# A sharded hybrid decoder layer: squares after casts, a later gate step, gate weights fetched earlier, six filling slabs moved

## The chip, the cores and the metric

The kernel runs on all 8 cores of one Trainium2 chip. Every core computes 64 of the 512 tokens' outputs and shares nothing with the others, so each reads all the weights. The metric is the device time of the slowest core, in microseconds (us); a time with a median is over the runs shown. TensorE (PE) does matrix products, VectorE (DVE), ScalarE (ACT) and GpSimd (POOL) the rest, SyncE (SP) issues the loads. The engines run programs of their own and meet only at semaphores.

## The reference, cut to what matters

```
h = rms_norm(x, norm_g)                                  # x: 512 x 2048
q, k, v, g_attn, xr, g_lru, m_attn, m_lru = split(h @ w_in)
ya = moba_attention(rms_norm(q), rms_norm(k), v) * silu(g_attn)     # 8 heads of 128
xr = causal_depthwise_conv(xr)                                       # 4 taps
r, i = sigmoid(xr @ w_r + b_r), sigmoid(xr @ w_i + b_i)              # per block of 128
a = exp(-8 r softplus(-lam));  h_t = a h_(t-1) + sqrt(1 - a^2) (i xr)   # scan over tokens
yb = h * silu(g_lru)
merged = sigmoid(m_attn) * (ya @ w_up_attn) + sigmoid(m_lru) * (yb @ w_up_lru)
x = x + merged @ w_out
x = x + (p @ w_ple) * sigmoid(rms_norm(x) @ w_ple_gate + b)
```

All of it is float32. A core needs xr and k for every token before its last one (the scan and the attention look back), but the other projections only for its own 64.

## The kernel before, in words

**Slabs.** The weights come as 268 slabs of 128 x 1024 floats (512 KB), read once, in the order of the table `SLABS` that `make_schedule` writes; w is a slab's number in it, and also the number of the step behind it. There are four kinds. A *unit* is one head of xr (units 0 to 7) or of k (units 8 to 15), two slabs each, against all 512 tokens: the slab is split into a rounded half (`split_hi`, ACT) and its remainder (`split_lo`, DVE), and PE multiplies three products per block of 128, 24 matmuls per slab. A *group* slab multiplies the 64 own tokens only, two matmuls; groups are named gl, q, ml, ga, ma, ub, ua, out, ple, gate. *rows* slabs are x itself for the attention values, with 24 matmuls like a unit, and *v* slabs follow them. Between two unit slabs lie four or five group slabs as filling; `V_FILL` and `FILL_SLABS` tell how many filling slabs are kept for the v stage and for the time behind the last unit. Up to the last half of the last unit (`LAST_HALF`) 125 slabs go ahead; it is w = 125.

**Loads.** SP issues all loads from one loop, in the order of `LOADS`: x pieces (8, of two chunks each) and first slabs mixed, then slabs by w. Each goes to a slot, and SP waits at a load until what lay in its slot has been used: a group slab until PE has multiplied it, a unit slab until it is split, an x piece until it is split and squared. There are 13 slots at first, 3 more (`lru`) once yb is done, 8 more (`late`) once `LAST_HALF` is multiplied, then merged, x1g, own and soft (5 in all), and 10 to 12 more behind the last rows slab.

**The start.** ACT scales and rounds each x chunk (`x_hi`), DVE takes its remainder (`x_lo`), ACT squares the piece (`x_square`), DVE adds the squares (`x_add`); PE's first units go along behind the chunks. Then the step "rstd": PE sums the squares over partitions, ACT takes two roots, DVE two reciprocals, and every later take of a unit needs the result.

**The steps of a head of xr.** Behind slab w each engine does what `STEPS[w]` lists; `make_steps` places it by `CHAIN_US`, a planned time per head, and `when`, which turns a planned time into a step. For head n they are: `xr_take` (DVE: scale the bank, then four convolution taps), `xc_split` (ACT rounds xc into parts, POOL takes the remainder), `gates` (PE: six matmuls, which need POOL's remainder), `decay` (ACT: two sigmoids, exp, tanh, each pair behind a table load; it also fetches and rounds the next head's gate weights, and POOL multiplies i by xc), `lru_root` (DVE: two operations), `lru_sqrt` (ACT), `scan` (DVE: product, scan, copy, which sets h_kept). `decay` of the next head waits for h_kept. Splits of later unit slabs stand between these, ten slabs ahead of their use (`SPLIT_LEAD`). All of it is written out in order, and every engine waits at its own next instruction, whatever stands behind it.

**Behind the last unit** a softmax for the last pair of heads runs beside 20 filling slabs; its transposed probabilities (`probs_turn`, `probs_keep`) must be there when PE starts on the rows slabs.

## Time and profile before

| | us |
|---|---|
| median of 2 runs | 532.32 (531.43 to 533.21) |
| the profiled execution's own time | 531.39 |
| its span, core 3 (the slowest; the fastest is 518.3) | 529.8 |
| PE busy in it | 474.1 (89%) |
| DVE, ACT, POOL busy | 188.0, 184.8, 48.3 |
| bytes read from memory | 147.18 MB |

The span runs from a core's first to its last instruction. Busy time of matmuls overlaps, so PE's 89% is not PE at its peak; where PE stands still, the trace tells which engine or transfer released it. The DMA share is the mean busy share of the core's 16 DMA engines in a stretch: 1.00 means that there was always a transfer for them.

### The profile page before, as it was taken

How to read it: one execution, taken by the hardware profiler on the slowest of the kernel's cores; microseconds unless marked ns; L12 is line 12 of the kernel's file. 1: busy time of each engine (PE TensorE's matmuls, PEld its weight loads, DVE VectorE, ACT ScalarE, POOL GpSimd, SP SyncE). 2: the span in 40 equal slices, each digit the busy share in tenths (PEclk: the TensorE clock that was granted, in tenths of full speed). 3: DMA queues.
4: the chain of work that ended last, by engine and by line, in shares of the span. 5: the costliest groups of instructions: out<-in, count | busy, mean ns of one | idle time of the engine just before them, and what ended most of it. 6: DMA issues, size and time to landing. Idle time of an engine off the chain costs nothing.

```text
span 529.8 us, 6561 instructions; the slowest of 8 cores (518.3 to 529.8 us)
## 1 busy us (share of the span) xinstructions
PE 474.1 (89%) x2205; PEld 265.8 (50%) x2205; DVE 188.0 (35%) x213; ACT 184.8 (35%) x233; POOL 48.3 (9%) x65
## 2 busy tenths in 40 slices
PE   0899799995999899999999999999999998776764
PEld 0675456563566566565655654387777332111111
DVE  1893748376584624432522502612100110010011
ACT  2864269655666362242332213433211000011100
POOL 1640032121312120000000000000000000000000
PEclk9999999997999999999999999999999999999998
DMA  6999787774777569977677689999999999999993
GB/s 195 325 281 340 247 241 262 227 221 164 238 259 244 201 225 303 331 275 274 228 270 289 231 277 308 273 346 332 347 302 332 343 327 315 345 334 313 341 325 154
DMA packets 41952, 148.14 MB, mean 280 GB/s; under 512 B 4800, under 2 KB 5952, under 8 KB 41920
## 3 DMA queue, kind: packets, MB, share of 16 engines
q1 hardware_dynamic: 40912, 146.80, 83.7%
q10 hardware_dynamic: 1008, 0.92, 0.7%
q8 instruction: 19, 0.31, 0.3%
q14 instruction: 13, 0.11, 0.1%
HBM read 147.18 MB, written 0.52 MB: 279 GB/s over the span
## 4 chain that ended last, share of the span: by engine, by line
PE 52%; DMA 17%; SPq 12%; DVE 6%; ACT 5%; issue 5%; POOL 1%; DVEq 0%; ACTq 0%; POOLq 0%
PE bank L570 18%; SPq L467 12%; PE bank L560 7%; PE bank L561 6%; PE bank L562 6%; DMA stage<-w_slabs 5%; DMA ring_stages<-w_slabs 4%; DMA lru_stages<-w_slabs 3%; DMA stage<-xT 3%; PE bank L583 3%; PE bank L596 3%; DVE xc L971 3%; PE bank L585 3%; PE bank L584 3%; DMA w_gates<-w_gates_in 3%
## 5 line engine op out<-in xcount | busy, mean ns | idle before, releaser
L560 PE MATMUL bank<-act,w_hl 128*128 128x512 f32 x256 | 104.4, 408 | 15.5 <-DVE act L906 15.5
L561 PE MATMUL bank<-act,w_hl 128*128 128x512 f32 x256 | 100.8, 394 | 0.0
L562 PE MATMUL bank<-act,w_hl 128*128 128x512 f32 x256 | 100.8, 394 | 0.0
L570 PE MATMUL bank<-stage,x_own 128*64 128x512 f32 x396 | 93.2, 606 | 0.0
L560 PEld LDWEIGHTS bank<-act,w_hl 128*128 128x128 f32 x256 | 48.6, 190 | 48.0 <-issue 38.7
L898 DVE TENSOR_TENSOR w_hl<-stage,w_hl 128x1024 fp32r<-128x1024 f32 x34 | 42.9, 1266 | 69.1 <-ACT w_hl L734 69.0
L562 PEld LDWEIGHTS bank<-act,w_hl 128*128 128x128 f32 x256 | 48.6, 190 | 10.7
L561 PEld LDWEIGHTS bank<-act,w_hl 128*128 128x128 f32 x256 | 48.8, 190 | 9.2
L570 PEld LDWEIGHTS bank<-stage,x_own 128*64 128x64 f32 x396 | 26.0, 138 | 50.8 <-issue 50.8
L734 ACT CAST w_hl<-stage 128x1024 fp32r<-128x1024 f32 x34 | 35.3, 1042 | 34.1 <-DMA stage<-w_slabs 26.4
L971 DVE SCALAR_TENSOR_TENSOR xc<-xr_pad,cols,xc 128x512 f32<-128x512 f32 x32 | 27.8, 869 | 3.9 <-DVE xr_pad L962 1.4
L583 PE MATMUL bank<-probsT_hi,w_hl 128*128 128x512 f32 x64 | 25.7, 402 | 0.0
L585 PE MATMUL bank<-probsT_hi,w_hl 128*128 128x512 f32 x64 | 25.0, 390 | 0.0
L584 PE MATMUL bank<-probsT_lo,w_hl 128*128 128x512 f32 x64 | 24.9, 390 | 0.0
L884 ACT ACTIVATE px<-bank,cols 128x512 f32<-128x512 f32 x16 | 10.9, 686 | 34.0 <-PE bank L585 34.0
L847 ACT ACTIVATE k_area<-k_area 128x512 f32<-128x512 f32 x8 | 5.0, 631 | 49.3 <-DVE k_area L1057 49.3
L1057 DVE TENSOR_TENSOR k_area<-bank,rstd 128x512 f32<-128x512 f32 x8 | 5.5, 690 | 42.9 <-PE bank L562 42.9
L827 ACT ACT_TABLE_LOAD x8 | 10.3, 1283 | 17.5 <-PE bank L680 12.4
L678 PE MATMUL bank<-parts,wg_hi 128*128 128x512 f32 x16 | 7.3, 454 | 10.1 <-POOL parts L536 10.1
L536 POOL TENSOR_TENSOR parts<-xc,parts 128x512 fp32r<-128x512 f32 x8 | 12.9, 1617 | 35.3 <-ACT parts L821 35.3
L583 PEld LDWEIGHTS bank<-probsT_hi,w_hl 128*128 128x128 f32 x64 | 12.0, 188 | 8.0 <-issue 5.7
L540 POOL TENSOR_TENSOR scratch<-scratch,xc 128x512 f32<-128x512 f32 x8 | 10.6, 1325 | 57.1 <-ACT scratch L828 57.1
(208 smaller groups left out, 518.9 us busy)
## 6 DMA issues: line engine op xcount, KB each, us to landing
stage<-w_slabs SPq DMA_DIRECT2D x173, 512.0 KB, 7.8
late_stages<-w_slabs SPq DMA_DIRECT2D x29, 512.0 KB, 18.6
lru_stages<-w_slabs SPq DMA_DIRECT2D x22, 512.0 KB, 8.1
ring_stages<-w_slabs SPq DMA_DIRECT2D x12, 512.0 KB, 19.1
stage<-xT SPq DMA_DIRECT2D x8, 512.0 KB, 14.9
probs_stages<-w_slabs SPq DMA_DIRECT2D x8, 512.0 KB, 19.4
soft_stages<-w_slabs SPq DMA_DIRECT2D x6, 512.0 KB, 19.8
px_stages<-w_slabs SPq DMA_DIRECT2D x4, 512.0 KB, 18.9
```

What stands on the lines that cost most here:

```text
L467: sy.dma_start(slot(i), src).then_inc(loaded[SLOT[i]], 16)
L560: pe.matmul(dst, hi, act[:, k, 0, :], start=k == 0, stop=False)
L561: pe.matmul(dst, hi, act[:, k, 1, :], start=False, stop=False)
L562: mm = pe.matmul(dst, lo, act[:, k, 0, :], start=False, stop=k == KC - 1)
L570: mm = pe.matmul(dst[a * OWN:(a + 1) * OWN, :], own, slab[:, a * SEQ:(a + 1) * SEQ], start=k == 0, stop=last)
L583: pe.matmul(dst, w_hi[:, split, part], probsT_hi[:, t, :], start=t == 0, stop=False)
L584: pe.matmul(dst, w_hi[:, split, part], probsT_lo[:, t, :], start=False, stop=False)
L585: mm = pe.matmul(dst, w_lo[:, split, part], probsT_hi[:, t, :], start=False, stop=t == TT - 1)
L596: mm = pe.matmul(v_acc[a * OWN:(a + 1) * OWN, i * P:(i + 1) * P], px[:, k % 4, i * P + a * OWN:i * P + (a + 1) * OWN], slab[:, h * P:(h + ...
L734: sc.copy(w_hi[:, at % SPLITS, :], slot(LOAD_OF["w", w])).then_inc(w_hi_ready, 1)
L898: dve.tensor_tensor(w_lo[:, at % SPLITS, :], slot(LOAD_OF["w", w]), w_hi[:, at % SPLITS, :].bitcast(F32), ALU.subtract).then_inc(w_split, 1)
L971: dve.scalar_tensor_tensor(out=xc, in0=xr_pad[:, k + 1:k + 1 + SEQ], scalar=tap, in1=xc, op0=ALU.mult, op1=ALU.add).then_inc(conv_done, 1)
```

## The change

- ACT's squares of x move behind the casts: two behind the fourth x piece, six behind all eight. DVE's adds move with them. x chunks are announced to PE one by one, not in pieces of two.
- The step rstd moves from behind slab 3 to behind slab 6, with the first gate weights' remainder on POOL; the splits of slabs 7 and 12 follow slabs 2 and 6, so that rstd stands ahead of the split of slab 12 (`FIRST_LEAD`).
- `gates`, `decay`, `lru_root`, `lru_sqrt` and `scan` of each head come 3 us later in the plan.
- The DMA of the next head's gate weights is issued in `xc_split`, not in `decay`.
- `V_FILL` is 0: six group slabs that lay between the v slabs now lie among the units, so `LAST_HALF` is w = 131, and the rows start at w = 157, not 151.

```diff
--- before.py
+++ after.py
@@ -36,6 +36,7 @@
 SLAB = 1024
 SPLITS = 3
 SPLIT_LEAD = 10
+FIRST_LEAD = 6
 HALF = SLAB // P
 PAIR = SLAB // SEQ
 QUAD = HEADS // 2
@@ -61,7 +62,7 @@
 CHUNKS = {"q": KC, "gl": KC, "ga": KC, "ml": KC, "ma": KC, "ub": HEADS, "ua": HEADS, "ple": PC, "out": KC, "gate": KC}
 
 FILL_SLABS = 16
-V_FILL = 6
+V_FILL = 0
 LAST_FILL = 3
 
 
@@ -115,8 +116,6 @@
 
 SPLIT_SLABS = [w for w in range(NW) if SLABS[w][0] in ("unit", "rows")]
 SPLIT_NO = {w: i for i, w in enumerate(SPLIT_SLABS)}
-SPLIT_FOR = {max(SPLIT_SLABS[i - SPLITS], SPLIT_SLABS[i] - SPLIT_LEAD): SPLIT_SLABS[i]
-             for i in range(4, len(SPLIT_SLABS))}
 
 
 XT_SLABS = KC // PAIR
@@ -145,10 +144,14 @@
     return next(w for w in range(NW) if DONE_US[w] >= us - 0.6)
 
 
+SPLIT_FOR = {max(2, SPLIT_SLABS[i - SPLITS], SPLIT_SLABS[i] - (FIRST_LEAD if i < 7 else SPLIT_LEAD)): SPLIT_SLABS[i]
+             for i in range(4, len(SPLIT_SLABS))}
+
+
 CHAIN_US = [DONE_US[3] + 7]
 for head in range(1, HEADS):
     CHAIN_US.append(max(DONE_US[UNIT_END[head]], CHAIN_US[-1] + 14))
-YB_AT = when(CHAIN_US[-1] + 24)
+YB_AT = when(CHAIN_US[-1] + 12+15)
 SOFT_AT = later(LAST_UNIT, 16)
 AREAS = [("stage", STAGES, None, None), ("lru", 3, YB_AT, None), ("late", 8, LAST_HALF, None),
          ("merged", 1, LAST_UNIT, GROUP_END[GROUP_OF["ua", 0]]), ("x1g", 1, LAST_UNIT, GROUP_END[GROUP_OF["out", 0]]),
@@ -191,18 +194,18 @@
     def at(w, name, arg=0):
         steps[w].append((name, arg))
 
-    at(3, "rstd")
+    at(6, "rstd")
     for u, (kind, h) in enumerate(UNITS):
         e = UNIT_END[u]
         if kind == "xr":
             us = CHAIN_US[u]
             at(when(us), "xr_take", u)
             at(when(us + 4), "xc_split", u)
-            at(when(us + 9), "gates", u)
-            at(when(us + 10), "decay", u)
-            at(when(us + 16.5), "lru_root", u)
-            at(when(us + 18.5), "lru_sqrt", u)
-            at(when(us + 20), "scan", u)
+            at(when(us + 12), "gates", u)
+            at(when(us + 12+1), "decay", u)
+            at(when(us + 12+7.5), "lru_root", u)
+            at(when(us + 12+9.5), "lru_sqrt", u)
+            at(when(us + 12+11), "scan", u)
         else:
             n = u - HEADS
             at(e, "k_take", n)
@@ -458,7 +461,7 @@
                     if before == "w":
                         wait_freed(sy, m)
                     else:
-                        sy.wait_ge(x_split, m + 1)
+                        sy.wait_ge(x_split, PAIR * (m + 1))
                         sy.wait_ge(x_squared, m + 1)
                 if what == "x":
                     src = xT[n]
@@ -528,10 +531,10 @@
 
             for w in range(len(STEPS)):
                 for name, n in STEPS[w]:
+                    if name == "rstd":
+                        wg_rest(0)
                     if name == "xc_split":
 
-                        if n == 0:
-                            wg_rest(0)
                         pool.wait_ge(xc_hi_ready, n + 1)
                         pool.tensor_tensor(xc_lo, xc2[:, n % 2, :], xc_hi.bitcast(F32), ALU.subtract).then_inc(xc_split, 1)
                     if name == "decay":
@@ -556,7 +559,7 @@
                     hi = w_hi[:, split, c * P:(c + 1) * P]
                     lo = w_lo[:, split, c * P:(c + 1) * P]
                     if first:
-                        pe.wait_ge(x_split, k // PAIR + 1)
+                        pe.wait_ge(x_split, k + 1)
                     pe.matmul(dst, hi, act[:, k, 0, :], start=k == 0, stop=False)
                     pe.matmul(dst, hi, act[:, k, 1, :], start=False, stop=False)
                     mm = pe.matmul(dst, lo, act[:, k, 0, :], start=False, stop=k == KC - 1)
@@ -763,16 +766,17 @@
             split_hi(0)
             x_hi(0)
             split_hi(1)
-            for i in range(1, XT_SLABS):
-                if i == XT_SLABS // 2:
-                    split_hi(2)
-                if i == XT_SLABS // 2 + 1:
-                    split_hi(3)
+            for i in range(1, XT_SLABS // 2):
                 x_hi(i)
-                if i >= 2:
-                    x_square(i - 2)
-            x_square(XT_SLABS - 2)
-            x_square(XT_SLABS - 1)
+            split_hi(2)
+            x_square(0)
+            x_square(1)
+            x_hi(XT_SLABS // 2)
+            split_hi(3)
+            for i in range(XT_SLABS // 2 + 1, XT_SLABS):
+                x_hi(i)
+            for i in range(2, XT_SLABS):
+                x_square(i)
             for w in range(len(STEPS)):
                 for name, n in STEPS[w]:
                     if name == "rstd":
@@ -819,6 +823,9 @@
                             sc.wait_ge(gates_done, n)
                         sc.wait_ge(conv_done, CONV * (n + 1))
                         sc.copy(xc_hi, xc2[:, n % 2, :]).then_inc(xc_hi_ready, 1)
+                        if n + 1 < HEADS:
+                            sc.wait_ge(wg_split, n + 1)
+                            sc.dma_start(w_gates[:, :], w_gates_in[n + 1]).then_inc(gates_loaded, 16)
                     if name == "decay":
                         sc.wait_ge(gates_done, n + 1)
                         if n >= 1:
@@ -826,9 +833,6 @@
                         b = [cols[:, c0 + n:c0 + n + 1] for c0 in (C_BR, C_BI)]
                         sc.activation(r_s, pk_r[:, :], ACT.Sigmoid, bias=b[0]).then_inc(r_ready, 1)
                         sc.activation(i_s, kb_i[:, :], ACT.Sigmoid, bias=b[1]).then_inc(i_ready, 1)
-                        if n + 1 < HEADS:
-                            sc.wait_ge(wg_split, n + 1)
-                            sc.dma_start(w_gates[:, :], w_gates_in[n + 1]).then_inc(gates_loaded, 16)
                         sc.wait_ge(r_ready, n + 1)
                         sc.wait_ge(decay_ready, 1)
                         sc.activation(a_s, r_s, ACT.Exp, scale=decay_neg[:, n:n + 1]).then_inc(a_ready, 1)
@@ -903,10 +907,10 @@
                 for c in range(PAIR):
                     k = i * PAIR + c
                     dve.wait_ge(x_hi_ready, k + 1)
-                    ins = dve.scalar_tensor_tensor(out=act[:, k, 1, :], in0=slot(n)[:, c * SEQ:(c + 1) * SEQ],
-                                                   scalar=cols[:, C_NORM + k:C_NORM + k + 1],
-                                                   in1=act[:, k, 0, :].bitcast(F32), op0=ALU.mult, op1=ALU.subtract)
-                ins.then_inc(x_split, 1)
+                    dve.scalar_tensor_tensor(out=act[:, k, 1, :], in0=slot(n)[:, c * SEQ:(c + 1) * SEQ],
+                                             scalar=cols[:, C_NORM + k:C_NORM + k + 1],
+                                             in1=act[:, k, 0, :].bitcast(F32), op0=ALU.mult, op1=ALU.subtract)\
+                        .then_inc(x_split, 1)
 
             def x_add(i):
                 dve.wait_ge(x_squared, i + 1)
@@ -929,22 +933,22 @@
             split_lo(0)
             x_lo(0)
             split_lo(1)
+            x_lo(1)
             dve.wait_ge(lam_den, 1)
             dve.reciprocal(mag, den).then_inc(lam_inv, 1)
             dve.tensor_tensor(qk_gain[:, :], cols[:, C_QG:C_QG + 1], cols[:, C_KG:C_KG + 1], ALU.mult).then_inc(gain_ready, 1)
-            for i in range(1, XT_SLABS):
+            for i in range(2, XT_SLABS):
                 if i == XT_SLABS // 2:
                     split_lo(2)
+                    x_add(1)
                 if i == XT_SLABS // 2 + 1:
                     split_lo(3)
                 x_lo(i)
-                if i in (3, 4, 5):
-                    x_add(i - 2)
-            dve.wait_ge(x_split, XT_SLABS)
+            dve.wait_ge(x_split, KC)
             dve.wait_ge(x_hi_ready, KC)
             dve.tensor_tensor(x_own[:, :, :], act[:, :, 0, OWN0:SEQ].bitcast(F32),
                               act[:, :, 1, OWN0:SEQ].bitcast(F32), ALU.add).then_inc(x_own_ready, 1)
-            for i in range(4, XT_SLABS):
+            for i in range(2, XT_SLABS):
                 x_add(i)
             for w in range(len(STEPS)):
                 for name, n in STEPS[w]:
```

**How the order moves, ScalarE, from the decay of head 5 to the xc rounding of head 7.** L734/L737 is a slab's split, L821/L825 xc_split, L842/L846 lru_sqrt, L827 to L835 and L834 to L839 decay, L751/L754 the rounding of gate weights, L803 the take of group ml. Before:

```order
L751 CAST wg_hi<-w_gates 128x256
L757 ACTIVATE xc<-valid,cols 128x512
L734 CAST w_hl<-stage 128x1024
L821 CAST parts<-xc 128x512
L842 ACTIVATE scratch<-scratch,tiny 128x512
L827 ACTIVATE scratch<-bank,cols 128x512
L828 ACTIVATE scratch<-bank,cols 128x512
L831 DMA w_gates<-w_gates_in 128x256
L834 ACTIVATE scratch<-scratch,decay_neg 128x512
L835 ACTIVATE scratch<-scratch,decay_pos 128x512
```

And with the change, on to head 7:

```order
L737 CAST w_hl<-stage 128x1024
L825 CAST parts<-xc 128x512
L828 DMA w_gates<-w_gates_in 128x256
L737 CAST w_hl<-stage 128x1024
L846 ACTIVATE scratch<-scratch,tiny 128x512
L834 ACTIVATE scratch<-bank,cols 128x512
L835 ACTIVATE scratch<-bank,cols 128x512
L838 ACTIVATE scratch<-scratch,decay_neg 128x512
L839 ACTIVATE scratch<-scratch,decay_pos 128x512
L754 CAST wg_hi<-w_gates 128x256
L737 CAST w_hl<-stage 128x1024
L846 ACTIVATE scratch<-scratch,tiny 128x512
```

A second split now stands between xc_split of head 6 and the root of head 5, and the DMA has moved up. Behind the last of these rows stands the take of ml (L803), and then xc_split of head 7; before, that take stood behind xc_split of head 7. On VectorE the remainders of both splits stand ahead of head 5's lru_root.

**TensorE, the gates of head 7.** L562/L565 ends a unit slab's blocks, L570/L573 is group slabs (two rows a slab), L678 to L683 the gates. Before:

```order
L562 MATMUL bank<-act,w_hl 128x512
L678 MATMUL bank<-parts,wg_hi 128x512
L679 MATMUL bank<-parts,wg_hi 128x512
L680 MATMUL bank<-parts,wg_lo 128x512
L678 MATMUL bank<-parts,wg_hi 128x512
```

With the change:

```order
L565 MATMUL bank<-act,w_hl 128x512
L573 MATMUL bank<-stage,x_own 64x512 x8
L681 MATMUL bank<-parts,wg_hi 128x512
L682 MATMUL bank<-parts,wg_hi 128x512
L683 MATMUL bank<-parts,wg_lo 128x512
```

Four group slabs moved in between unit slab and gates; in all, 69 slabs stand ahead of them and not 63, the six more being group slabs.

**ScalarE, the end of the softmax.** L858/L862 is the last exp, L734/L737 the splits of rows slabs, L874/L878 the copy of the last transposed probabilities. Before:

```order
L858 ACTIVATE s_own,exp_sum<-s_own,neg_max 128x512
L734 CAST w_hl<-stage 128x1024 x2
L799 ACTIVATE ma<-bank,rstd_tok 128x512
L874 CAST probsT_hi<-bank 128x4x128
L734 CAST w_hl<-x1g_stage 128x1024
```

With the change:

```order
L862 ACTIVATE s_own,exp_sum<-s_own,neg_max 128x512
L737 CAST w_hl<-stage 128x1024 x2
L737 CAST w_hl<-merged_stage 128x1024
L878 CAST probsT_hi<-bank 128x4x128
```

The third rows slab's split has moved ahead of the copy.

## Rows read from the trace of the kernel before

**Rows 1.** TensorE's waits, core 3: engine, line, releaser: total, times, longest
```profile
PE bank L560 <- DVE act L906: 15.5, 3, 14.6
PE bank L678 <- POOL parts L536: 10.1, 3, 5.5
```

**Rows 2.** windows of core 3: window, busy of each engine, PEclk, DMA share, GB/s
```profile
65.00:183.00 118.00, 110.61 (x469) 68.12 (x469) 72.75 (x85) 74.24 (x92) 26.87 (x21) 0.97 0.71 231
...
128.00:134.00 6.00, 5.82 (x16) 2.85 (x18) 5.06 (x7) 2.79 (x5) 0.09 (x1) 0.56 0.07 22
...
320.00:520.00 200.00, 176.21 (x945) 83.56 (x944) 29.11 (x34) 35.27 (x49) 0.00 (x0) 1.00 1.00 328
```

**Rows 3.** timeline, SyncE's issues and the last slab: start, duration, engine, line
```profile
312.64 4.50 SPq L467 DMA_DIRECT2D late_stages<-w_slabs  x8
...
522.92 1.08 PE L570 MATMUL bank<-lru_stages,x1g 128*64 128x512 f32 x4 [0.18 <-DMA lru_stages<-w_slabs]
```

**Rows 4.** the page's DMA issues: count, KB each, median us to landing
```profile
late_stages<-w_slabs SPq DMA_DIRECT2D x29, 512.0 KB, 18.6
```

**Rows 5.** timeline, TensorE: waits (in brackets) and four group slabs (171.02)
```profile
32.25 0.47 PE L560 MATMUL bank<-act,w_hl 128*128 128x512 f32 x1 [0.63 <-DVE act L906]
...
63.42 0.47 PE L678 MATMUL bank<-parts,wg_hi 128*128 128x512 f32 x1 [2.67 <-POOL parts L536]
...
113.30 3.22 PE L570 MATMUL bank<-stage,x_own 128*64 128x512 f32 x14
...
128.18 0.76 PE L678 MATMUL bank<-parts,wg_hi 128*128 128x512 f32 x1 [5.52 <-POOL parts L536]
...
171.02 3.65 PE L570 MATMUL bank<-stage,x_own 128*64 128x512 f32 x16
...
182.20 0.47 PE L678 MATMUL bank<-parts,wg_hi 128*128 128x512 f32 x1 [1.86 <-POOL parts L536]
```

**Rows 6.** chain of waits, two v slabs of two rounds: start, us, what
```profile
355.52 1.90 PE bank L596 x32
363.94 1.90 PE bank L596 x32
```

**Rows 7.** timeline, ScalarE, heads 4 to 7 and the rows stage
```profile
123.52 0.41 ACT L751 CAST wg_hi<-w_gates 128x256 fp32r<-128x256 f32 x1 [3.01 <-DMA w_gates<-w_gates_in]
...
131.21 1.28 ACT L827 ACT_TABLE_LOAD   x1 [3.18 <-PE bank L680]
...
151.38 1.28 ACT L827 ACT_TABLE_LOAD   x1 [3.95 <-PE bank L680]
...
164.23 1.28 ACT L827 ACT_TABLE_LOAD   x1 [2.57 <-DVE y_own L985]
...
169.64 1.05 ACT L734 CAST w_hl<-stage 128x1024 fp32r<-128x1024 f32 x1
...
177.59 1.28 ACT L842 ACT_TABLE_LOAD   x1 [6.90 <-DVE scratch L977]
...
179.52 0.61 ACT L821 CAST parts<-xc 128x512 fp32r<-128x512 f32 x1
...
347.54 1.05 ACT L734 CAST w_hl<-x1g_stage 128x1024 fp32r<-128x1024 f32 x1 [4.71 <-DMA x1g_stage<-x_rows]
```

**Rows 8.** timeline, VectorE, the start and heads 5 to 7
```profile
13.03 1.41 DVE L906 SCALAR_TENSOR_TENSOR act<-stage,cols,act 128x512 fp32r<-128x512 f32 x2 [3.48 <-ACT act L742]
...
161.83 0.69 DVE L982 TENSOR_TENSOR scratch<-scratch 128x512 f32<-128x512 f32 x1
...
163.95 0.20 DVE L985 COPY y_own<-scratch 128x64 f32<-128x64 f32 x1
...
170.79 1.22 DVE L898 TENSOR_TENSOR w_hl<-stage,w_hl 128x1024 fp32r<-128x1024 f32 x1 [6.65 <-ACT w_hl L734]
...
176.03 0.68 DVE L976 TENSOR_TENSOR scratch<-scratch 128x512 f32<-128x512 f32 x1
```

**Rows 9.** timeline, GpSimd, the xc remainder of head 7
```profile
180.27 1.68 POOL L536 TENSOR_TENSOR parts<-xc,parts 128x512 fp32r<-128x512 f32 x1 [9.65 <-ACT parts L821]
```


## The prediction

> **What bounds the kernel now.** The views were read in this order: TensorE's waits, windows, timelines. TensorE's waits before the tail are two: for the first x chunks, 15.5 us, and for POOL's remainder of xc ahead of the gates, 10.1 us in three [rows 1]. The windows say where time counts. Between 65 and 183 us the DMA engines are 0.71 busy: TensorE sets the pace, for slots come free only as it multiplies. From 320 to 520 us their share is 1.00 at 328 GB/s [rows 2]: the transfers set it, 524,288 bytes / 328 GB/s = 1.60 us a slab. The switch lies where the eight late slots open: SyncE issues into them at 312.64, right when slab 125 is multiplied, and the last slab is waited for until 522.92 [rows 3]. Call the first moment T; behind it come slabs 142 to 267, 126 of them, in one stream. From T to the end of the span are 529.8 - 312.6 = 217.2 us. A microsecond saved on TensorE before T is saved at the end; one saved behind T is not, unless the stream runs dry.
>
> **The change part by part.** The sum is made against the profiled run's 529.8 us of span, 531.39 in all (1.6 around it), 0.9 under the median of the two.
>
> *Six filling slabs moved.* Four group slabs take 3.65 us [rows 5], 0.91 each, so T comes 6 x 0.91 = 5.5 us later; but the stream behind T is six slabs shorter, 6 x 1.60 = 9.6. Net 4.1 us gained, if the stream stays full.
>
> *Start.* TensorE begins at 14.59, when DVE's second remainder of the pair (13.03, 1.41 us for two [rows 8]) is done; with one announcement per chunk it begins after the first, 0.7 earlier. The other two waits for x chunks are 15.5 - 14.6 = 0.9 [rows 1]; one of them, 0.63 at 32.25 [rows 5], comes of the squares between the casts. Together 1.6 us. The squares lie on ACT beside DMA-bound loading and free slots a few microseconds later; transfers are queued deep there, so this costs nothing, and if it did, the rstd step would be late next.
>
> *Root ahead of the split.* The wait at head 0's gates is 2.67 us [rows 5]. ACT no longer waits for slab 12's transfer before it takes the root, which brings the first xc forward by several microseconds, and the gates follow later. 2.7 gained.
>
> *Gates later, weights earlier.* Head 4's gates waited 5.52 us, head 7's 1.86 [rows 5]. In the first ACT had stood 3.01 for the gate weights' DMA [rows 7]; issued in xc_split it has some 6 us more. Behind that wait the granted clock is 0.56 from 128 to 134 [rows 2], so of 6 us some 2.6 are lost to the lower level, 1.2 GHz. All of it goes at head 4.
>
> But this doesn't add up freely, for the steps of the heads are themselves a chain, and TensorE, no longer held, runs into it at head 7. A lap goes from the start of one decay to the next. Its pieces: decay to the next split 5.4 us (164.23 to 169.64), 0.7 more where the bias of a later head is laid (an estimate from one ACT operation of this size); the xc rounding 0.6; a split 1.0 on ACT [rows 7] and 1.2 for the remainder; the root pair 1.5 (176.03 to 177.59) and ACT's square root with its table 1.9 (177.59 to 179.52); the scan 2.3 (161.83 to the copy's end at 164.15) [rows 7, 8]. A plain lap is 6.1 + 0.6 + 1.0 + 1.2 + 1.5 + 1.9 + 2.3 = 14.6, with four handovers of about 0.1: 15.0 us. In the changed order:
> - head 3's decay to head 4's: 15.0 and 2 for q's norm, which ACT and DVE pass between them: 17.
> - head 4's to 5's: 15.
> - head 5's to 6's: 16, for a second split stands ahead of the root.
> - head 6's decay to head 7's xc remainder: 5.4, split 1.0, remainder 1.2, take and convolution 4.1 (from 1.15 behind 170.79 to 176.03), root 1.5, square root 1.9, then the take of ml, now ahead, with a table and an operation like the square root's 1.9, rounding 0.6, POOL 1.7 [rows 7 to 9]; with handovers 19.5.
>
> That is 67.5 us from head 3's gates. They end at 113.3 before [rows 5], and with the change at 113.3 + 1.8 (two more group slabs ahead) - 1.6 - 2.7 = 110.8. So head 7's remainder is there at 178.3. TensorE's own work between the two was 182.2 - 113.3 less the waits 5.5 and 1.9 and the clock's 2.6: 58.9; four more group slabs make it 62.5, so it arrives at 173.3 and waits 5 us. Measured against before: the same gates began at 182.2; with 5.5 us of added slabs that is 187.7, and now 178.3: 9.4 gained. After a wait of this size the clock fell once [rows 2, 5]; I take the same 2.6 loss again. 6.8 remain, which hold the start, head 0, 4 and 7.
>
> Here a page is weighed. The row shows the lower level behind 5.52 us of standing; behind 1.86 us the matmul's time, 0.47, is as at 32.25 behind 0.63 [rows 5]. The Trainium skill, page "TensorE: Matmul & The Clock Gate", Part 1, has the throttled state as the default that activity lifts, so any idle stretch long enough brings it back. The trace agrees; by that rule the 2.6 stand as in the sum, and had the clock stayed up the result would be 519.9.
>
> *Behind T.* The third rows slab's split now stands ahead of the copy of the last probabilities. That cast stood 4.71 us for its transfer and began at 347.54, 34.9 behind T [rows 3, 7]; the order of loads behind T is the same, so the copy comes after 36. TensorE's first two v slabs of the rows stage start at 355.52 [rows 6], behind two rows slabs of about 5.65 us each (8.4 a round less three short slabs), so it reached the rows near 344.2, 31.6 behind T. It will stand there some 6 us, with the copy, its remainder and a split's remainder ahead. It has slabs ahead of the transfers, and 29 slots are open; but without the filling slabs a round of the rows stage, 8.4 us for four slabs (355.52 to 363.94) [rows 6], becomes 7.5 for three, where the stream needs 3 x 1.6 = 4.8, so slots fill. The last rows find few transfers in flight. Bounded by 0 (the queue never empties) and 6 (the whole wait turns into an idle stream); I take 2, nearer to 0, for a load lands 18.6 us behind its issue [rows 4], which is about 12 transfers issued ahead.
>
> Sum: 4.1 + 6.8 - 2 = 8.9. 529.8 - 8.9 = 520.9, with 1.6: **522.5 us**. About 2% is what a measurement here can tell from no change; this is 1.7 to 1.8% down. The fastest core is 11.5 us ahead in span and must have fewer of these waits; it gains less, and the cores come together.
>
> **Rivals.**
> - *The chain keeps up.* Laps shorter by 1.3 us each and TensorE never stands at head 7: 5 + 2.6 more, 514.9. For it: one lap before took 12.9 us (151.38 to 164.23) [rows 7]. Against: the order behind head 6 is longer by a take.
> - *The rows stall reaches the transfers.* The full 6 us instead of 2: 526.5. For it: the copy behind a DMA wait is certain by the order. Against: the depth of the queue.
> - *The waits don't go.* Gates wait elsewhere on other engines as much as now and only the slab trade is left: 531.4 - 4.1 + 2 = 529.3. For it: planned times have not matched the trace.
> - *The chain loses: slower than before.* With more handovers of blocked engines each lap is as long as the longest before, 20.2 us between heads 4 and 5 (131.21 to 151.38) [rows 7], three laps are 60 instead of 48: 12 us more standing at head 7, 534.5. It decides from laps of 19 us on, where 9 us are lost and the gain is gone. For it: splits that wait for a slab, roots behind splits. Against: that long lap held the 5.52 us wait itself.
>
> **How the numbers follow.** Forecast 0.42 (own range 518 to 527), chain keeps up 0.20, stream runs dry 0.13, waits stay 0.15, chain loses 0.10. Memory rate differs a little among cores, 2 us either way. The range runs from 512.5 under the second case to 530 over the fourth, and leaves out most of the last and the edges. Faster by over 2% means under 521.7: the second case and about two fifths of the first, 0.38. Slower by over 2%, above 543, needs the last at double price: 0.04. Within: 0.58.
>
> **What would show it.** TensorE's waits: no 2.67 at head 0, none above 1 us at heads 1 to 6, one of about 5 at head 7, with the clock down behind it; the start at 13.9. The late slots open at about 311.3 on core 3 (312.6 + 5.5 - 6.8) and all cores lie within a few us. The DMA share from there to the end 1.00 but for a dip before the last rows slab; a wait of about 6 us at the first rows slab. It would be wrong if waits at head 7 are near 0 or over 12, or if the share falls below 0.95 in the tail.

## The result, and the profile after

The change takes the kernel from 531.9 to **525.0 us** (medians of 8 and 9 runs on one chip); the ratio is 0.987, interval 0.9855 to 0.9888. That is faster, clear of the interval, and by less than 2%. Run again later beside other kernels on another chip it was 523.25 against 528.3, ratio 0.991 (0.988 to 0.994). In some executions pairs of cores hold a granted clock of 0.81 for 100 us and more, which mostly adds some 20 us; ratios leave these out, and where a kernel showed nothing else the text says so.

The cores' spans in the profiled execution, the slowest and the fastest of them:

```profile
core 0: 524.7 us, clock 0.984
...
core 3: 517.2 us, clock 0.991
...
core 5: 523.8 us, clock 0.982
```

Before, core 3 was the slowest, with 529.8. Now it is the fastest: 12.6 us gone, almost twice what the kernel gained. TensorE's waits on core 0, the slowest now (waited for: us in total, times, longest):

```profile
core 0 of [0, 1, 2, 3, 4, 5, 6, 7], span 524.7 us
...
PE bank L563 <- DVE act L910: 12.0, 1, 12.0
PE bank L681 <- POOL parts L539: 6.6, 2, 6.1
...
PE bank L586 <- DVE probsT_lo L1080: 3.9, 1, 3.9
...
PE bank L614 <- DVE tok L1007: 2.7, 1, 2.7
```

The first line answers to L560's in [rows 1], which is core 3's: 12.0 for 15.5 (core 3 has 12.0 now as well). The second is the gates' wait: two instead of three, and the long one is now at head 7. L586 is the first rows slab, L614 the turn of gl, where nothing waited before. TensorE on core 3 at head 7's gates (start, us, line, idle before in brackets):

```profile
169.73 3.17 PE L573 MATMUL bank<-stage,x_own 128*64 128x512 f32 x14
179.08 0.76 PE L681 MATMUL bank<-parts,wg_hi 128*128 128x512 f32 x1 [6.17 <-POOL parts L539]
179.64 0.63 PE L682 MATMUL bank<-parts,wg_hi 128*128 128x512 f32 x1
...
183.48 0.63 PE L564 MATMUL bank<-act,w_hl 128*128 128x512 f32 x1
...
184.19 0.40 PE L563 MATMUL bank<-act,w_hl 128*128 128x512 f32 x1
```

It stands 6.17 us, then a matmul takes 0.63 instead of 0.40 until 183.9: the lower clock, as behind the 5.52 of [rows 5]. What it waits for ends here (ACT's take of ml and rounding, then POOL's remainder):

```profile
176.18 0.69 ACT L803 ACTIVATE ml<-bank,rstd_tok 128x512 f32<-128x512 f32 x1
176.77 0.61 ACT L825 CAST parts<-xc 128x512 fp32r<-128x512 f32 x1
...
177.52 1.31 POOL L539 TENSOR_TENSOR parts<-xc,parts 128x512 fp32r<-128x512 f32 x1 [11.64 <-ACT parts L825]
```

The remainder is there at 178.8; forecast was 178.3. And the stages on core 3 (TensorE, weight loads, DVE, ACT, POOL busy; granted clock, DMA share, GB/s):

```profile
65.00:183.00 118.00, 109.80 (x464) 66.13 (x463) 74.92 (x87) 74.10 (x93) 26.64 (x21) 0.98 0.76 250
172.00:183.00 11.00, 4.83 (x15) 3.16 (x12) 4.29 (x5) 6.30 (x8) 1.31 (x1) 0.73 0.61 235
...
320.00:500.00 180.00, 161.54 (x896) 80.85 (x894) 29.04 (x34) 35.25 (x49) 0.00 (x0) 1.00 1.00 330
...
320.00:520.00 200.00, 170.17 (x928) 82.67 (x926) 31.17 (x37) 35.88 (x50) 0.00 (x0) 0.99 0.95 314
```

Set against [rows 2], TensorE is still the bound of the head stage (DMA 0.76). The last row has 0.95 because this core is done inside it: up to 500 us the share is 1.00, and the last slab is over at 511.5. The ends of the stream on this core, SyncE's issue into the late slots and the last slab on TensorE:

```profile
311.35 5.21 SPq L470 DMA_DIRECT2D late_stages<-w_slabs  x8
...
510.37 1.08 PE L573 MATMUL bank<-stage,x1g 128*64 128x512 f32 x4 [0.19 <-DMA stage<-w_slabs]
```

**Two numbers carry the rest.** T is the end of the first half slab of the last unit on TensorE, where the late slots open; E - T is the time from there to the end of the last slab. Means over the eight cores of one profiled execution each, with the spread of T:

| kernel | T | T by core | E - T | slabs behind T |
|---|---|---|---|---|
| before | 307.6 | 302.4 to 314.8 | 210.7 | 142 |
| change | 313.6 | 311.0 to 317.2 | 201.8 | 136 |

So the mean core gained 2.9 us (8.9 behind T less 6.0 ahead of it), and the kernel, whose time is its slowest core's, 6.9 in the medians (5.1 between these two executions). The rest came from cores drawing together.

The 6.0 ahead of T are what six more slabs cost, and nothing was won against them on the mean core: its waits at the gates are 7.0 us in sum before and 6.7 with the change, and 1.9 at the turn of gl are new. Core 3 had 10.1 before, so it shows a gain there that the mean core doesn't have.

### The profile page after: what moved, and what is told of

It reads as the page before. It is cut to its first block, busy times and chain, and to the rows that moved or that the text cites. A ratio compares the mean times of both kernels' runs of the same rounds, so it can differ in the third digit from the quotient of the medians.

```text
span 524.7 us, 6560 instructions; the slowest of 8 cores (517.2 to 524.7 us)
## 1 busy us (share of the span) xinstructions
PE 473.8 (90%) x2205; PEld 269.0 (51%) x2205; DVE 188.7 (36%) x213; ACT 183.5 (35%) x232; POOL 51.5 (10%) x65
## 4 chain that ended last, share of the span: by engine, by line
PE 61%; DMA 10%; SPq 9%; DVE 7%; ACT 7%; issue 5%; POOL 0%; ACTq 0%; DVEq 0%; POOLq 0%
PE bank L573 20%; PE bank L563 9%; SPq L470 9%; PE bank L564 8%; PE bank L565 8%; DMA stage<-w_slabs 5%; PE bank L586 3%; DMA merged_stage<-x_rows 3%; PE bank L588 3%; PE bank L587 3%; PE bank L599 3%; DVE xc L975 2%; DMA stage<-xT 2%; ACT w_hl L737 1%; DVE scratch L987 1%
## 5 line engine op out<-in xcount | busy, mean ns | idle before, releaser
L565 PE MATMUL bank<-act,w_hl 128*128 128x512 f32 x256 | 100.8, 394 | 0.0
L573 PE MATMUL bank<-stage,x_own 128*64 128x512 f32 x412 | 97.2, 606 | 0.0
L902 DVE TENSOR_TENSOR w_hl<-stage,w_hl 128x1024 fp32r<-128x1024 f32 x33 | 41.4, 1258 | 69.2 <-ACT w_hl L737 69.0
L565 PEld LDWEIGHTS bank<-act,w_hl 128*128 128x128 f32 x256 | 48.8, 191 | 10.7
L573 PEld LDWEIGHTS bank<-stage,x_own 128*64 128x64 f32 x412 | 26.9, 138 | 51.8 <-issue 51.8
L737 ACT CAST w_hl<-stage 128x1024 fp32r<-128x1024 f32 x33 | 34.3, 1042 | 40.3 <-DMA stage<-w_slabs 34.0
L586 PE MATMUL bank<-probsT_hi,w_hl 128*128 128x512 f32 x64 | 26.4, 413 | 3.9 <-DVE probsT_lo L1080 3.9
L588 PE MATMUL bank<-probsT_hi,w_hl 128*128 128x512 f32 x64 | 25.6, 400 | 0.0
L1065 DVE RECIPROCAL s_own<-s_own 128x512 f32<-128x512 f32 x4 | 13.4, 3353 | 14.5 <-ACT s_own L858 14.5
L586 PEld LDWEIGHTS bank<-probsT_hi,w_hl 128*128 128x128 f32 x64 | 12.4, 194 | 8.3 <-issue 5.8
L1045 DVE SCALAR_TENSOR_TENSOR tok<-bank,x_rstd,gate_bias 128x512 f32<-128x512 f32 x2 | 1.5, 750 | 40.9 <-PE bank L573 40.9
```

The lines of the kernel that those rows point to most:

```text
L565: mm = pe.matmul(dst, lo, act[:, k, 0, :], start=False, stop=k == KC - 1)
L573: mm = pe.matmul(dst[a * OWN:(a + 1) * OWN, :], own, slab[:, a * SEQ:(a + 1) * SEQ], start=k == 0, stop=last)
L586: pe.matmul(dst, w_hi[:, split, part], probsT_hi[:, t, :], start=t == 0, stop=False)
L588: mm = pe.matmul(dst, w_lo[:, split, part], probsT_hi[:, t, :], start=False, stop=t == TT - 1)
L737: sc.copy(w_hi[:, at % SPLITS, :], slot(LOAD_OF["w", w])).then_inc(w_hi_ready, 1)
L902: dve.tensor_tensor(w_lo[:, at % SPLITS, :], slot(LOAD_OF["w", w]), w_hi[:, at % SPLITS, :].bitcast(F32), ALU.subtract).then_inc(w_split, 1)
```

## Experiments

All times are medians in us. "Before" differs by chip (525.5 to 528.3 in the three groups below), so times are compared within a group. T and E - T are of one profiled execution of each kernel, E - T as a mean over cores; the same kernel, the change, had 201.8 in one and 200.5 in the other.

### First group: parts of the change

**Slabs alone**, in the kernel before:

```
-V_FILL = 6
+V_FILL = 0
```

> The kernel before with V_FILL = 0 alone: six group slabs stand ahead of the last unit, nothing else is changed. Theory A (the end is T, the moment at which the late slots open, plus one stream of transfers): T comes 5.5 us later, the stream is six slabs shorter (9.6 us), so the median falls by 4.1 us, to about 527.8, ratio 0.992, if the new spacing of the units leaves the gate waits near 10 us. Theory B (filling slabs in the v stage are hidden there, and moving them only delays T): the median rises by up to 5.5 us, ratio 1.010.

Measured 560.0, ratio 1.054 (1.044 to 1.064); all four executions had cores held at 0.81, so the ratio has the hold in it. Cores 0 and 1 of the profiled one were not, and still took 541.5 and 540.3. TensorE's waits on core 0:

```profile
PE bank L678 <- POOL parts L536: 22.3, 6, 7.9
PE bank L560 <- DVE act L906: 11.8, 2, 11.1
```

E - T was 200.2, so the stream behind T shrank as forecast, while T on these two cores stood at 336.2 and 334.5. The six slabs are 5.5 us of work ahead of T, and T came 27 to 29 us later than the kernel before's 307.6 (on another chip). The rest is longer waits, 22.3 us on core 0 for 6.3 before, and the lower clock behind them: the gates' places, 9 planned us behind the take, now fall where the remainder isn't ready, at six heads. With these places the trade of slabs loses more than it brings.

**The change with its slabs put back:**

```
-V_FILL = 0
+V_FILL = 6
```

> The changed kernel with V_FILL = 6 again, all else as changed. Theory A: it loses the 4.1 us of the slab trade, so it stands at about 529, ratio to the kernel before 0.995. Theory B: the trade was worth nothing and it stays at 525 or falls below. The rival on waits: four slabs fewer ahead of head 7's gates make TensorE stand about 3.5 us longer there (about 9.5 instead of 6.1), which moves nothing at the end since the remainder of xc comes when the chain of heads allows.

Every execution had one or more pairs of cores at the 0.81 clock (545.7 median), so no ratio is given. The granted clock (last column but two) on cores 3 and 4 of one execution:

```profile
core 3: us, PE busy (x), PEclk, DMA share, GB/s
140.00:180.00 40.00, 36.57 (x159) 1.00 0.77 229
180.00:220.00 40.00, 40.00 (x174) 1.00 0.87 287
```

```profile
core 4: us, PE busy (x), PEclk, DMA share, GB/s
140.00:180.00 40.00, 38.16 (x144) 0.81 0.70 222
180.00:220.00 40.00, 40.00 (x149) 0.81 0.75 244
```

The six undisturbed cores span 517.4 to 522.9, T from 303.8 to 305.8. It is repeated below.

**The gate weights' load back in the decay step.**

```
 ... (at "xc_split")
-                        if n + 1 < HEADS:
-                            sc.wait_ge(wg_split, n + 1)
-                            sc.dma_start(w_gates[:, :], w_gates_in[n + 1]).then_inc(gates_loaded, 16)
 ... (at "decay", behind the second sigmoid)
+                        if n + 1 < HEADS:
+                            sc.wait_ge(wg_split, n + 1)
+                            sc.dma_start(w_gates[:, :], w_gates_in[n + 1]).then_inc(gates_loaded, 16)
```

> The changed kernel with the gate weights' DMA issued in decay again. Theory A (laps of the heads' chain decide from head 3 on, and the DMA lands 4 to 8 us behind its issue while the decay step takes 5.1 us to the rounding): every lap in which it lands late is longer by up to 3 us, four laps some 5 us, ratio 0.997 and a wait of ScalarE for w_gates again. Theory B (the DMA lands in time in most laps): same as the changed kernel within 1 us, ratio 0.987.

Measured 522.6 us against 525.6 before, ratio 0.995 (0.992 to 0.998). A smaller gain than the change's own 0.987 and 0.991, but those are from other chips; the third group has the pair on one chip. The trace shows what the load does: ScalarE waits for the gate weights again (2.9 to 7.1 us in sum by core), and TensorE then waits 1.2 to 5.4 us at head 6's gates on seven cores, where the change has 0.5. On core 0:

```profile
PE bank L681 <- POOL parts L539: 9.5, 2, 5.4
```

```profile
152.74 0.40 ACT L754 CAST wg_hi<-w_gates 128x256 fp32r<-128x256 f32 x1 [3.77 <-DMA w_gates<-w_gates_in]
```

**The gates back at 9 planned us behind the take**, and the later steps with them:

```
-at(when(us + 12), "gates", u)
+at(when(us + 9), "gates", u)
-at(when(us + 12+1), "decay", u)
+at(when(us + 10), "decay", u)
 ... (lru_root at 16.5, lru_sqrt at 18.5, scan at 20)
-YB_AT = when(CHAIN_US[-1] + 12+15)
+YB_AT = when(CHAIN_US[-1] + 24)
```

> The changed kernel with gates, decay, root, square root and scan planned at 9, 10, 16.5, 18.5 and 20 us again. Theory A (ScalarE and VectorE set the laps, and TensorE waits for them wherever its gates stand): the waits move from head 7 to earlier heads, their sum grows by some microseconds, but T moves by under 2 us: ratio 0.985 to 0.992. Theory B (the three microseconds were what took the waits away): waits of 2 to 5 us at several heads, T 5 us or more later, ratio 0.997 or above.

561.0, and the 0.81 clock on some cores in every execution. Core 7 of the profiled one, not held there, took 531.3. TensorE's waits for the gates on it:

```profile
PE bank L681 <- POOL parts L539: 19.9, 5, 6.4
```

Five waits and 19.9 us, where the change has two and 6.7. By the order of the kernel, a gates step that comes too early doesn't only wait: TensorE's next unit slab, which the next head needs, is behind it, so the chain it waits for gets later as well.

### Second group: the change, its slabs, its two waits

**The change again** (no edit).

> The change itself once more, beside the other three on one chip, so that they can be set against it and not only against the kernel before. Both theories: 525 us, 0.987 of the kernel before; last-unit half slab 131 done at 311 to 317 us by core, and the end 202 us behind it.

523.25 (5 runs), T 311.7 on average (309.5 to 313.6), E - T 200.5, mean span over the five executions 518.0. Beside it on this chip the kernel before has a mean span of 521.2 (14 executions). So the mean core gained 3.2 us and the slowest 5.2 (526.8 to 521.6 on average): the first result again, from many executions.

**Its slabs put back, again** (`V_FILL = 6` for `0`, as above).

> The change with its six filling slabs put back among the v slabs (V_FILL = 6); start, root and heads as in the change. My theory: the change's gain is the waits that it takes out ahead of the last unit, and the slabs are worth little by themselves, since the 5.5 us of filling slabs bring the PE to head 7's gates before its chain is there. So the PE is at the last unit's half slab at about 304.5 us on every core (the undisturbed cores of the earlier run show 304 to 306), the end 209 us behind it: cores 513 to 517 us, a time of 518 to 520, at least as fast as the change. Rival, the prediction's own term for the slabs (-4.1 us): 4 us slower than the change, 529. Rival, the change's gain is all slabs: as slow as the kernel before, 532.

Eight of eleven executions had the 0.81 clock. The other three took 524.2, 524.8 and 526.1, in the median 1.5 us above the change, 3.5 below the kernel before (ratio 0.994, 0.989 to 0.999). On the four undisturbed cores of the profiled execution T was 305.4 on average and E - T 210.2. Against the change's 311.7 and 200.5 the slabs cost 6.3 us ahead of T and save 9.7 behind it. The forecast had 5.5 and 9.6, so the term is right in kind; 2.8 of its 4.1 show in the mean span (520.8 and 518.0) and 1.5 in the time, which is the slowest core's. The slabs also move the waits: with them back TensorE waits 3.2 us at head 3's gates and 0.7 at head 5's, and not at all at head 7's, where the change waits 6.2. So the 6.3 is not slab work alone. My theory for this run (at least as fast as the change) was wrong.

It also tells the rest of the change apart. Start, root, load and gates together, without the slabs, leave the mean span about as it was (520.8 in three executions for 521.2 before) and take 3.3 us off the slowest core (523.5 for 526.8, means over executions).

**The third rows slab's split behind the last copy of probabilities.**

```
+SPLIT_FOR[next(w for w in range(ROWS_AT[0] - 4, NW) if w not in SPLIT_FOR)] = SPLIT_FOR.pop(
+    next(w for w in SPLIT_FOR if SPLIT_FOR[w] == ROWS_AT[2]))
```

> The change with the split of the third rows slab moved from before the last probs_keep to behind it, on the two engines that make it; nothing else. Takes away the 2.2 to 3.9 us that the PE waits for probsT_lo at the first rows slab (and the 3 or so of lower clock behind it). My theory: behind the last unit the stream of slabs sets the end (DMA share 1.00), so the wait goes and the time stays within 1 us of the change, 525. Rival, the prediction's price for this wait: 2 us faster, 523. Rival, the wait held up the stream through the slots that it keeps: 4 us or more faster, 521 or less.

The wait at the first rows slab is gone on every core (1.8 to 5.0 us by core in the run of the change beside it). The time went from 523.25 to 521.9, the mean span only from 518.0 to 517.7. E - T went from 200.5 to 199.3, which is no more than the change differs from itself (201.8 and 200.5). So these microseconds of TensorE bring back between nothing and 1.3, less than the price of 2.

**Head 7's gates and what follows them 9 planned us later.**

```
             us = CHAIN_US[u]
+            late = 9 if u == HEADS - 1 else 0
-            at(when(us + 12), "gates", u)          (and decay, roots, scan)
+            at(when(us + late + 12), "gates", u)
-YB_AT = when(CHAIN_US[-1] + 12+15)
+YB_AT = when(CHAIN_US[-1] + 9 + 12+15)
```

The gates then stand four slabs later (behind w = 72, not 68), and the three `lru` slots open five slabs later.

> The change with head 7's gates, decay, roots and scan, and the stage that waits for them, placed 9 planned us later (the gates 4 slabs later, behind the half slab of the first k unit); heads 0 to 6 as they were. Takes away the PE's 6.1 us wait at head 7's gates and the lower clock behind it (together 9 to 10 us by the gap at slab 69). My theory: what the PE saves ahead of the last unit comes out at the end one to one: half slab 131 done some 7 us earlier, about 306, and the time 518. Rival, the chain of head 7 only hands its wait on, to the first scores: a wait of 4 us or more there, and a time within 2 us of the change. Rival, the stream runs dry: the PE arrives 7 us earlier and waits for the loads of the last stage, so that the end moves under 3 us, 522 or more.

**513.6**, ratio 0.973 (0.971 to 0.976): 9.7 us under the change. TensorE's waits on core 3, and the cores:

```profile
PE bank L587 <- DVE probsT_lo L1081: 2.8, 1, 2.8
...
PE bank L682 <- POOL parts L540: 0.5, 1, 0.5
```

```profile
core 2: 512.0 us, clock 0.992
...
core 6: 506.8 us, clock 0.993
```

T fell to 303.1 with a spread of 301.8 to 304.1, and E - T is 200.5, the same number as in the change. Of the 8.6 us at T, 6.2 are the wait, the same on all eight cores; the rest is the lower clock behind it (0.63 us a matmul for 0.40, for some 5 us). What is saved ahead of T arrives at the end: the mean span fell by 8.3 (518.0 to 509.7). The rest of the 9.7 is spread that closed.

### Third group: what is left

**Both moves.**

> The change with both moves that took time off it: head 7's steps 9 planned us later and the third rows slab's split behind the last probs_keep. If the stream alone sets the end behind the last unit, the second move adds what it added alone (523.25 to 521.9 us), so 512 us. Rival: with the PE earlier by head 7's wait, the tail has less slack, the rows wait (4.3 and 5.2 us on two cores in the run of head 7 alone) costs more, and taking it away gives 3 us or more: 510.5 or less. Rival: the two overlap and it stays at 513.6.

512.8 on this chip, ratio 0.976 (0.972 to 0.979), where head 7's move alone had 0.973 on the other. T 303.2, E - T 200.2. The rows wait, 2.3 to 6.2 us by core with head 7's move alone, is gone, and E - T is about what it was there, 200.5. Across two chips anything under 2 us stays open.

**And four more slabs ahead** (`FILL_SLABS = 12`, the third rows slab's split one slab earlier).

> The same with four more group slabs ahead of the last unit (FILL_SLABS 12 for 16). The prediction's trade by itself, now where the heads' chain is covered: four slabs give the PE 3.6 us before the last unit and take 4 x 1.61 = 6.4 us from the stream behind it, so 2.8 us faster than the run with both moves, 509. Rival, the trade is used up, since the slab stages are full ahead of the last unit and the PE now waits for probabilities that had 16 slabs of cover and have 12: no gain or 1 to 3 us slower, 512 to 515.

**509.9**, ratio 0.971 (0.968 to 0.975), 2.9 us under both moves where 2.8 was worked out; the mean span fell by 2.2 (509.1 to 506.9). T rose by 3.3 to 306.5, E - T fell by 5.6 to 194.6. TensorE waits at the first rows slab again, 1.7 us on every core, and it costs nothing that could be seen. On core 0 (columns as in the stage rows above):

```profile
65.00:183.00 118.00, 116.51 (x502) 69.89 (x500) 76.20 (x87) 72.36 (x91) 26.48 (x20) 1.00 0.84 259
320.00:500.00 180.00, 160.33 (x889) 79.94 (x885) 27.64 (x32) 32.92 (x47) 0.00 (x0) 1.00 0.99 324
```

TensorE is busy 116.5 of 118 us in the heads' stretch, for 109.8 on core 3 of the change, and the transfers 0.99 of the tail. Both moves alone already have the 116.5: it comes of head 7's move, not of the slabs. This is the best version found, 15.6 us below the kernel before beside it. The cores lie within 1.7 us.

**The start alone** (the kernel before with the start part of the change).

> The kernel before with the start part of the change alone (squares behind casts, root at slab 6, first splits 6 ahead, split semaphores by chunk, first gate weights' remainder at the root's step); slabs, weights' load and head offsets as before. My theory, from slab 12's end, 59.2 us on average before and 56.1 in the change: 3 us less ahead of the heads on every core, of which the end keeps what the waits at heads 4 to 7 do not eat: 1 to 3 us faster than the kernel before. The prediction's terms for this part: 1.6 for the start and 2.7 for head 0's gates, 4.3 faster. Rival, the waits at the gates of heads 3 to 7 take all of it: within 1 us of before.

524.4 against 525.5, ratio 0.998 (0.995 to 1.002), and the mean span is not lower (519.3 for 518.6). Slab 12 ends at 56.6 on average, 2.1 us ahead of the kernel before's (58.7, profiled on another chip; the expectation's 59.2 and 56.1 are 58.7 and 56.3 in the traces). The heads eat it: the wait at head 0's gates is gone, and yet the gates' waits sum to 6.9 us on the mean core, for 7.0 before. Core 2:

```profile
109.11 0.47 PE L681 MATMUL bank<-parts,wg_hi 128*128 128x512 f32 x1 [1.72 <-POOL parts L539]
...
124.81 0.76 PE L681 MATMUL bank<-parts,wg_hi 128*128 128x512 f32 x1 [4.80 <-POOL parts L539]
...
179.09 0.47 PE L681 MATMUL bank<-parts,wg_hi 128*128 128x512 f32 x1 [2.32 <-POOL parts L539]
```

Core 3 of the same execution had 1.6 in the second place and 1.6 in the third. With the gates where they were, the chain of heads decides when TensorE goes on, core by core, and an earlier start is paid back as waiting. This run has the slabs of the kernel before on the chip of both moves, and its E - T is 207.7, for 200.2 there: the six slabs save 7.5 us behind T on this chip, where they saved 8.9 and 9.7 on the others.

**Both moves, with the gate weights' load late.**

> The run with both moves, but the load of the next head's gate weights back in the decay step. Tells what the earlier load is worth where no other wait hides it. My theory: the planned laps of the chain have 3 us of room at the gates with the 12 us offset, so little: 0 to 2 us slower than with both moves. Rival, the prediction's view that the load stood in the lap of every head from 3 on: the waits come back at the gates of heads 6 and 7 (PE for the weights' remainder, 3 us or more in sum, and the lower clock behind them), 3 to 6 us slower.

514.4 for 512.8, 1.6 us slower, inside the 0 to 2 us of the theory. A wait of 0.9 to 3.1 us at head 6's gates comes back on five of the eight cores, as on core 1:

```profile
154.04 0.47 PE L684 MATMUL bank<-parts,wg_hi 128*128 128x512 f32 x1 [1.95 <-POOL parts L542]
```

So the earlier load is worth some 1.6 us where nothing else covers it (5 runs each, 511.8 to 513.7 and 512.8 to 516.2).

## Why the prediction was right, and where not

The range held 525.0, though 525.0 lies nearer to the 526.5 of a rival (the rows stall reaches the transfers) than to the 522.5 of the forecast; E - T decides against that rival. By its steps:

- **T and the tail.** Right, and it bears everything after. E - T, as a mean over cores, lies between 199.3 and 201.8 in all nine profiled executions with 136 slabs behind T, whatever was done ahead of it.
- **Slabs, -4.1.** Right in parts (+6.3 and -9.7 measured for +5.5 and -9.6, though on other chips 8.9 and 7.5 were saved behind T), too large in the time: 1.5. Where the heads are covered, four slabs gave 2.9 in the time and 2.2 in the mean span, about the 0.7 a slab that was priced. That a mean saving is the kernel's saving was not right.
- **Start and head 0, 1.6 + 2.7.** TensorE began at 10.26 on core 3, where 13.9 was forecast, and at 13.5 on core 1, the latest; it varies by core as before, and the mean moved from 12.3 to 11.5. Slab 12 ended 2.4 us earlier on average and the wait at head 0's gates is gone. The forecast put these savings into the chain of heads instead of adding them up, and the start alone shows why: it is worth 1.1 us by itself, within the noise.
- **The chain of heads, on core 3.** By the forecast: remainder of head 7 at 178.3, wait 5, clock 2.6, T near 311.3. Measured: 178.8, 6.17, about 2.2, and 311.3. No wait above 1 us was forecast at heads 1 to 6, and the gates' second wait is 0.5. Two misses cancel in this: head 3's gates ended at 109.3, 1.5 ahead of the forecast 110.8, and from there to the remainder it took 69.5 us, not 67.5. The laps were 17.5, 15.9, 16.7 and 19.3 us for 17, 15, 16 and 19.5. That the place where TensorE meets the chain came out to a microsecond is partly luck.
- **The missed wait.** The turn of gl now stands 1.0 to 2.7 us for its product, 1.5 on core 3 and 2.7 on cores 0 and 5, the slowest two. DVE's part of it comes late, on core 0 (DVE, then TensorE, in order of time):

```profile
87.63 0.75 DVE L1007 SCALAR_TENSOR_TENSOR tok<-bank,rstd_tok,tok 128x512 f32<-128x512 f32 x1 [1.99 <-ACT tok L800]
```

```profile
88.63 1.09 PE L614 MATMUL bank<-ident,tok 128*128 128x128 f32 x4 [2.69 <-DVE tok L1007]
```

  The walk through the laps began at head 3's gates, so a step of another kind at head 2 was out of it. In the change's second profile six of eight cores show 1.0 here, so its cost, too, is a matter of single cores. On cores 0, 2 and 5 the lower clock follows it for some 3 us. Core 0, the row from 88 us on (busy, granted clock, DMA share, GB/s):

```profile
88.00:92.00 4.00, 3.37 (x10) 0.57 0.05 17
```

- **Behind T, 2.** The wait came, 2.2 to 4.9 us instead of 6. Its price is not shown by any run. The DMA share stays at 1.00 up to 500 us, without the dip that was forecast. Taking the wait out gave 1.3 in the time and 0.3 in the mean span once, and nothing that could be seen another time. E - T is 199.3 to 201.8 in the six executions that have the wait (up to 7.1 us on one core) and 199.3 to 200.2 in the three that don't. On core 3 the part behind T shrank by 11.2, where 9.6 - 2 was forecast.
- **From one core to eight.** This is what failed. The sum took core 3's savings, 8.9, off the kernel's time. Core 3 saved 12.6 and was no longer the slowest; the mean core saved 2.9; the kernel's time is the maximum, and it fell by 6.9. The term that doesn't carry over is the 6.8 for start and heads: with 5.5 of added slabs, T moved by -1.3 on core 3, as forecast, by +6.0 on the mean core and by +2.4 at the latest one. Before, T was spread over 12.4 us, and it follows the waits at the gates: cores 3 and 7, the two slowest, had drawn 10.1 [rows 1] and 10.9 us, core 4, the fastest, 2.8.

```profile
core 7 of [0, 1, 2, 3, 4, 5, 6, 7], span 529.2 us
...
PE bank L678 <- POOL parts L536: 10.9, 3, 5.6
```

```profile
core 4 of [0, 1, 2, 3, 4, 5, 6, 7], span 518.3 us
...
PE bank L678 <- POOL parts L536: 2.8, 2, 1.9
```

  With the change every core waits 6.6 or 6.7 there. The text said that the cores would come together, and then priced none of it.

Rivals: "the chain keeps up" (514.9, 7.6 under the forecast) is what head 7's move brought about: 8.6 us at T, 9.7 in the time. So its price was about right and its condition, shorter laps, wasn't met. "The rows stall reaches the transfers" (526.5) is excluded by E - T. "The waits don't go" (529.3), with only the slab trade left, is not the kernel's time, but it is close to what the mean core did: 7.0 us of waits became 6.7 and a new 1.9, and 2.9 us were gained. "The chain loses" is what the slabs bring without the later gates, and the gates at 9 with everything else: both slower than before even on undisturbed cores. The mechanism is real, only not in this kernel.

## What to carry to other kernels

Find the moment from which a fixed stream sets the end, and measure every edit by its arrival there and by the time behind it; the two hardly mix. A chain that runs beside the main engine sets the place of the steps that meet it: here head 7's step 9 planned us later cost nothing that shows, and steps 3 planned us too early stopped the engine, lowered its clock and delayed the chain too. Once that was right, moved work paid as priced (2.9 us for 2.8); whether an earlier start then pays, no run shows. On eight cores forecast the distribution: a wait that strikes some cores and not others is paid in full by the maximum, and the slowest core's profile overstates what its removal brings (12.6 us on that core, 2.9 on the mean one, 6.9 in the time).

## What the hardware showed

The 0.81 clock is neither of TensorE's two levels. In the two profiled executions with the slabs put back it begins at 116 to 120 us on the six cores it takes and ends at 276 to 281, with TensorE busy throughout and behind it. It costs some 20 us. Core 4 of the first of them:

```profile
120.00:280.00 160.00, 158.16 (x585) 0.81 0.72 227
280.00:300.00 20.00, 20.00 (x89) 1.00 0.79 251
```

With the slabs alone it stands from about 106 to 267, with the early gates from 102 to 263 on two cores and from 203 to 364 on four others. It comes in pairs of neighbouring cores (0 and 1, 2 and 3, 4 and 5, 6 and 7): one pair, two or more. Where the transfers set the pace it costs little: in the profiled run of both moves with the gate weights' load late, cores 6 and 7 have it from 404 to 507 us, and their spans are 509.9 and 509.7 with a mean of 509.8 over the eight (E - T 201.1 and 201.2, for 197.5 to 200.9 on the others). Core 6:

```profile
404.00:507.00 103.00, 92.61 (x334) 0.81 0.94 313
```

It was in 23 of 26 executions of the slabs alone, the slabs put back (twice) and the early gates, and in none of 29 of the change, head 7's move, both moves and four more slabs. But kernels that differ from these by one small edit have it too: 1 of 5 with the rows split late, 2 of 10 with the weights late, 1 of 5 with both moves and the weights late (and 1 of 11 of the start alone). So the 29 show that it is rarer there, not that it can't come.

The Trainium skill, page "TensorE: Matmul & The Clock Gate", Part 1, tells of a limit on peak current that holds a die at 13/16 of the clock, 0.8125, once three of its cores multiply without pause, as long as the load lasts. The level agrees with these traces. That a die falls as one doesn't: two cores of a die were at 0.81 beside two at 1.00. Nor does the end: it comes at 280 us on core 4 above, with TensorE busy 20.00 of the next 20. And the condition is not enough here: in the change all eight cores are dense (TensorE busy 110 of 118 us on core 3) and none was held there.

The three kernels that show it often have waits of 3 us and more at gates ahead of 150 us; the change has its long one at 179 only. That is a coincidence, not a cause shown. On one of the six cores the hold follows such a wait with no stretch at the lower level between; pairs that were not held resumed within 0.5 to 1.5 us of each other, those that were within 0.4 to 0.8; cores 6 and 7 in the run just shown had no wait at gates over 1.4 us, and that 250 us earlier; and the kernel before has waits of 5.5 us on some cores and rarely falls. What trips it stays open.
